# Prompt attention in a hybrid decoder step: one stream of units per head, or two interleaved streams

## The diff under test

Only `prompt_attention` changes.

- A pair has 17 units instead of 18. Sixteen are of 128 queries, in two streams by turns: stream 0 takes query blocks 7, 7, 6, 6, 5, 5, 4, 4 (both heads of the pair), stream 1 takes 0, 0, 1, 1, 2, 2, 3, 3. The seventeenth does the last 16 queries of both heads, in two times 32 output rows (of which the first 16 columns are used).
- The loops over pairs are written out. PE's step u is: flips of u, values of u - 1, an output turn if a group of four units has ended three units earlier, one piece of the next pair's projections, scores of u + 2.
- The projections of a pair are twelve pieces, all in bank 7, one per step in the first twelve steps of the pair before; the first pair's twelve stand alone ahead of the units. Keys of both heads are one product of 128 columns. Weights, queries, keys and values have two buffers.
- In the value products of the sixteen units the flipped probabilities are stationary (128 columns) and the values move (64 columns); the output has queries on partitions. Four units (two heads, two query blocks) share bank 6. DVE multiplies the four by the reciprocals of the sums on the way out of PSUM, PE turns the result (two transposes), ACT copies it into `z`. The seventeenth unit keeps the old form and divides its probabilities.
- Stream 0's flips are copied by ACT (first four blocks) and DVE (the rest), stream 1's by DVE alone.
- SP loads the tables, then the weights of pairs 0 and 1, then stores the latent rows.

The core of the diff (added lines; helpers and the old lines are left out):

```diff
+            def unit(u):
+                p, n = divmod(u, UNITS)
+                if n == UNITS - 1:
+                    return p, 2, 0, NB, 0
+                s, k = n % 2, n // 2
+                return p, s, k, (NB - 1 - k // 2, k // 2)[s], k % 2
+            def base(u):
+                p, s, k, i, e = unit(u)
+                turn = (k + p) % 2
+                return (4 * turn, 2 + turn, 3 * (p % 2))[s]
...
+                    def piece(p, n):
+                        if n == 0:
+                            pe.wait_ge(g[f"pair_w{p % 2}"].sem, ...)
+                        if p or n:
+                            pe.wait_ge(g["proj_out"].sem, g["proj_out"].at(p * PIECES + n))
+                        if n < 9:
+                            at, c = TILES[n % 3]
+                            src, wt, m, k = (Z_KV, wk(p), slice(0, P), 2) if n < 3 else (Z_Q, wq(p), slice((n - 3) // 3 * P, (n - 3) // 3 * P + P), 3)
+                            for q in range(k):
+                                last = mm(ps[:, 7, 0:c], wt[:, q, m], z[:, src + q, at:at + c], ...)
+                        else:
+                            for i in range(4 * (n - 9), min(4 * (n - 9) + 4, NB + 1)):
...
+                    def values(u):
+                        p, s, k, i, e = unit(u)
+                        copied(pe, u)
...
+                        for kb in range(i + 1):
+                            if s < 2:
+                                at = HD * (2 * s + e)
+                                last = mm(ps[:, 6, at:at + HD], PT[s][k % 2][:, kb, :], V[p % 2][:, kb, HD * e:HD * e + HD], ...)
...
+                    def turn_out(u, pieces):
+                        pe.wait_ge(g["o_out"].sem, g["o_out"].at(groups(u + 1)))
+                        pe.wait_ge(g["proj_out"].sem, g["proj_out"].at(pieces))
+                        if u > 3:
+                            pe.wait_ge(g["values_out"].sem, g["values_out"].at(groups(u)))
+                        for s in range(2):
+                            last = nc.tensor.transpose(ps[:, 7, P * s:P * s + P], O[:, s, :, :]..., self.c("ident"))
...
+                    for n in range(PIECES):
+                        piece(0, n)
+                    scores(0)
+                    scores(1)
+                    for u in range(TOTAL + 3):
+                        if u < TOTAL:
+                            flip(u)
+                        if 1 <= u <= TOTAL:
+                            values(u - 1)
+                        if u >= 3 and u - 3 < TOTAL and group_end(u - 3):
+                            turn_out(u - 3, pieces_done(u))
+                        if u < TOTAL and u // UNITS + 1 < PAIRS and u % UNITS < PIECES:
+                            if u >= 3 and group_end(u - 3):
+                                pe.wait_ge(g["values_out"].sem, g["values_out"].at(groups(u - 2)))
+                            piece(u // UNITS + 1, u % UNITS)
+                        if u + 2 < TOTAL:
+                            scores(u + 2)
...  # ACT
+                    for to in (KT[0][64:96, 1, :], KT[1][64:96, 0, :], KT[1][64:96, 1, :]):
+                        nc.scalar.copy(to, KT[0][64:96, 0, :])
+                    for n in range(PIECES):
+                        piece_out(0, n)
+                    exp(0)
+                    exp(1)
+                    for u in range(TOTAL + 3):
+                        ... flip_a(u), group_out(u - 3), rest_out(u - 1), piece_out(next pair), exp(u + 2), sample_queries
...  # DVE
+                    def rest_probs(u):
+                        dve.wait_ge(g["s_exp"].sem, g["s_exp"].at(u + 1))
+                        link(nc.vector.reciprocal(rs_r[:, :], sum_r[:, :]))
+                        nc.vector.tensor_scalar(E_r[:, :], E_r[:, :], rs_r[:, :], None, ALU.mult).then_inc(g["probs"].sem, 1)
+                    def group_in(u):
+                        dve.wait_ge(g["s_exp"].sem, g["s_exp"].at(u + 1))
+                        link(nc.vector.reciprocal(rs[:, :], sums[:, k // 2 % 2, :]))
+                        dve.wait_ge(g["s_pv"].sem, g["s_pv"].at(u + 1))
...
+                        tt(O..., ps[:, 6, 0:4 * HD]..., rs..., ALU.mult).then_inc(g["o_out"].sem, 1)
...
+                    for u in range(TOTAL + 3):
+                        ... flip_v(u), group_in(u - 1), neg_max(u + 2), one of six rotate steps, rest_probs(u + 1)
```

More of the change, by code:

```diff
@@ L1596, in prompt_attention @@
[L1596 to L1610, removed]
+            E = [[sb(f"E{s}{q}", [P, (8, 4)[s] * P]) for q in range(2)] for s in range(2)]
@@ new lines, in by_act, with by_dve, copied, before_in_stream @@
+            def by_act(u):
+                return sum(unit(v)[1] != 1 for v in range(u))
+            def by_dve(u):
+                return sum(unit(v)[1] != 2 for v in range(u))
+            def copied(engine, u):
+                s = unit(u)[1]
+                if s != 1:
+                    engine.wait_ge(g["pt_out"].sem, g["pt_out"].at(by_act(u + 1)))
+                if s != 2:
+                    engine.wait_ge(g["flip_v"].sem, g["flip_v"].at(by_dve(u + 1)))
+            def before_in_stream(u):
+                p, s, k, i, e = unit(u)
+                v = u - 4 if s < 2 and k >= 2 else u - 5 if s < 2 else u - UNITS
+                return v if v >= 0 and s == unit(v)[1] else -1
@@ L1612, in prompt_attention, with group_end, groups @@
+            def group_end(u):
+                n = u % UNITS
+                return n < UNITS - 1 and n % 4 == 3
+            def groups(u):
+                return sum(group_end(v) for v in range(u))
             with nc.Block() as block:
@@ L1631, in scores @@
+                    def scores(u):
+                        p, s, k, i, e = unit(u)
                         if u == 0:
                             pe.wait_ge(g["kpe_done"].sem, g["kpe_done"].at(2))
[L1634 to L1637, removed]
+                        if u % UNITS == 0:
+                            pe.wait_ge(g["proj_out"].sem, g["proj_out"].at(p * PIECES + 9))
+                            pe.wait_ge(g["q_rot"].sem, g["q_rot"].at(2 * p + 2))
+                        for v in former(u):
+                            copied(pe, v)
+                        heads = ((e, slice(0, P), slice(i * P, i * P + P)),) if s < 2 else tuple((e, slice(REST * e, REST * e + REST), slice(LAST, LAST + REST)) for e in range(2))
@@ L1643, in scores @@
[L1643 to L1696, removed]
@@ L1698, in _ @@
                 @block.scalar
                 def _(act):
[L1700 to L1706, removed]
```

324 lines of the change are left out of this document (223 added, 101 removed).

## What the kernel has to compute

```
q      = rms_norm(zq) @ w_uq            # per head 64 plain + 32 rotary columns
c_kv   = rms_norm(zkv)                  # 256 latent columns, shared by the heads
s      = (q_nope . (c_kv @ w_uk) + q_pe . k_pe) * SM_SCALE   # causal
p      = softmax(s, over keys)
o_a    = p @ (c_kv @ w_uv)              # 64 columns per head
```

## Baseline

| | us |
|---|---|
| median of 3 runs | 3454.63 (3453.88 to 3455.72) |
| profiled execution, its own time | 3475.15 |
| its span | 3473.4 |
| prompt attention in it, 803.0 to 1254.1 | 451.1 |

### Profiler output for the unedited kernel

The page is one execution under the profiler, slowest core; times in us unless marked ns, Lnnn a source line. Parts: engine busy times, 40 slices in busy tenths (PEclk is TensorE's granted clock), DMA queues, the critical chain, the costliest instruction groups (busy, mean ns, idle before and its releaser), DMA issues. The chain is left out here.

```text
span 3473.4 us, 56271 instructions
## 1 busy us (share of the span) xinstructions
PE 2995.5 (86%) x24206; PEld 2644.7 (76%) x24206; DVE 1301.7 (37%) x1912; ACT 838.3 (24%) x1508; POOL 290.7 (8%) x239
## 2 busy tenths in 40 slices
PE   3997999986888879996699999999545999999995
PEld 3997888863555556563599999999324999999994
DVE  2143566533334334402433333333465333333333
ACT  2112444302333324301311111111222111111111
POOL 0222444310000013200000000000000000000000
PEclk8997999957888879988799999999777999999997
DMA  2110000001000026420111111111061111111111
GB/s 94 42 42 16 3 3 3 15 15 41 8 0 9 0 97 215 139 100 0 42 44 42 42 48 42 42 42 42 0 24 37 43 42 48 42 42 42 46 42 54
DMA packets 53491, 147.13 MB, mean 42 GB/s; under 512 B 21840, under 2 KB 22224, under 8 KB 52592
## 3 DMA queue, kind: packets, MB, share of 16 engines
q1 hardware_dynamic: 44144, 107.45, 11.1%
q0 software_dynamic: 9216, 37.75, 3.1%
HBM read 137.67 MB, written 7.51 MB: 42 GB/s over the span
## 5 line engine op out<-in xcount | busy, mean ns | idle before, releaser
L386 PE MATMUL ps<-h_ffn,mlp_split 128*128 128x362 f32 (+1 forms) x4608 | 768.6, 329 | 54.5 <-DVE mlp_split L555 54.5
L386 PEld LDWEIGHTS ps<-h_ffn,mlp_split 128*128 128x128 f32 x4608 | 766.0, 190 | 56.1 <-issue 56.1
L386 PE MATMUL ps<-mlp_u,mlp_split 128*128 128x362 f32 (+1 forms) x4608 | 768.1, 328 | 11.1 <-DVE mlp_u L567 11.1
L386 PEld LDWEIGHTS ps<-mlp_u,mlp_split 128*128 128x128 f32 x4608 | 761.1, 189 | 15.8 <-DVE mlp_u L567 15.8
L573 DVE TENSOR_TENSOR y<-y,ps 128x362 f32<-128x362 f32 (+1 forms) x384 | 181.3, 528 | 466.6 <-PE ps L386 466.6
L526 ACT CAST mlp_split<-mlp_raw 128x1024 fp32r<-128x1024 f32 x128 | 134.3, 1049 | 619.6 <-PE ps L386 608.0
L386 PE MATMUL ps<-h,in_split 128*128 128x362 f32 (+1 forms) x1440 | 241.8, 330 | 28.4 <-POOL in_split L447 28.4
L565 DVE TENSOR_TENSOR mlp_relu<-mlp_relu 128x1088 f32<-128x1088 f32 x64 | 82.7, 1293 | 489.4 <-ACT mlp_relu L539 489.4
L386 PEld LDWEIGHTS ps<-h,in_split 128*128 128x128 f32 x1440 | 241.5, 189 | 29.2 <-issue 29.2
L539 ACT ACTIVATE mlp_relu<-ps 128x362 f32<-128x362 f32 (+1 forms) x192 | 77.0, 474 | 531.2 <-PE ps L386 531.2
L555 DVE TENSOR_TENSOR mlp_split<-mlp_raw,mlp_split 128x1024 fp32r<-128x1024 f32 x128 | 156.1, 1219 | 16.4 <-ACT mlp_split L526 10.5
(11 more groups left out here) (382 smaller groups left out, 3351.2 us busy)
## 6 DMA issues: line engine op xcount, KB each, us to landing
mlp_raw<-w_mlp_dram SPq DMA_DIRECT2D x128, 512.0 KB, 3.5
in_raw<-w_in_dram SPq DMA_DIRECT2D x20, 512.0 KB, 3.6
x<-x_dram SPq DMA_DIRECT2D x2, 4352.0 KB, 14.6
y_dram<-x SPq DMA_DIRECT2D x1, 4352.0 KB, 11.7
out_ring<-w_out_dram SPq DMA_DIRECT2D x8, 512.0 KB, 3.5
pa_w<-w_pair_dram SPq DMA_DIRECT2D x4, 640.0 KB, 4.1
pa_rope<-rope_dram SPq DMA_DIRECT2D x1, 1088.0 KB, 6.3
ckv_dram<-z SPq DMA_DIRECT2D x1, 1088.0 KB, 8.5
```

Of the source, the lines that this page charges most:

```text
L386: last = self.nc.tensor.matmul(out, w[:, a, k, m], rhs[:, b, rk, at:at + c], start=(start and n == 0), stop=(stop and n == 2))
```

## A guess before measuring

PE was taken as the bound, losing time to waits and a 0.85 clock. Stage: 53 + 4.9 + 291.8 + 2.5 + 10 = 362 against 451 us, 89 less, so 3366 from the 3454.63 median; range 3320 to 3415.

## On the chip

Faster: a run takes 3.1% less time than it did.

The changed kernel takes 3348.02 us (median of 4 runs, 3340.15 to 3353.24) against 3454.26 for the kernel before in the same comparison: ratio 0.9691 [0.9678, 0.9704], 106 us less. Measured again, with other runs of the kernel before, it took 3349.57, ratio 0.9671 [0.9652, 0.9691]. The prediction was 3366.

What follows compares the result with a forecast made beforehand.

Steps and rivals of the forecast that it cites:

- stage start to first scores: First pair's twelve projection pieces, alone and sharing one bank: first scores between 847 and 864, taken as 856, 53 us.
- a pair: Each of the first three pairs: units 49.4, last queries 4.5, projections 20.0, stalls 2.7 and 2.4, together 79.0 us.
- the last pair: Fourth pair, without projection pieces: 49.4 + 4.5 + 2.4 + 1.0 = 57.3 us.
- piece waits a pair: Projection pieces behind an output turn wait for ACT's two copies from the same bank: 0.9 us, three times per pair.
- rest unit's stall: PE's flips of the last 16 queries wait for normalising queued on DVE behind the next pair's first maximum: 2.4 us.
- falls of the clock in the steps: Clock losses at the ends of pairs and in the last pair: 10 us, between 0 and 40.
- rival 2: Copies or exponentials still come late, so the 50.9 us of PE waits come back: 3417 us; chance 0.08.
- rival 1: PE bound, but the granted clock stays at 0.85, costing 48 us in place of 10: 3404 us; chance 0.17.
- rival 3: Value products with 128-column loads and short moves keep PE at clock 0.50, making it slower: 3619 us; chance 0.06.
- 0.1 for the change of kind: PE loses 0.1 us whenever it switches between kinds of product, such as flips, values or projection pieces.
- no gain on PE: Value passes with probabilities stationary stay at 0.113 us each, because the 128-column load sets the time.
- about 1.0 in all: Last pair's steps before 7- and 8-block units, without pieces: softmax comes late for PE, about 1.0 us in total.

Runs made afterwards that it cites:

- one_ahead: Changed kernel with each engine back in the old order (scores of the next unit, flips, values, then piece), all other parts kept: 3468.71 us, ratio 1.0035.
- rest_early: Changed kernel with the last 16 queries' division on DVE ahead of the next pair's first maximum instead of behind it: 3338.23 us, ratio 0.9645.
- one_ahead_piece: As one_ahead, but with the output turn and the next pair's projection piece between a unit's flips and its values: 3421.51 us, ratio 0.9899.
- after_again: Second profile run of the unmodified changed kernel: 3349.57 us, ratio 0.9671 to the kernel before; stage 338.1 us at granted clock 0.91.
- first_banks: Changed kernel with the first pair's twelve projection pieces in six banks by turns instead of one: 3332.2 us, ratio 0.9635.
- all_three: Changed kernel with the edits of rest_early and first_banks, plus the output turn behind its step's scores: 3311.44 us, ratio 0.9577.
- v_stationary: Changed kernel with the sixteen units' value products in the old form, values stationary and flipped probabilities moving: 3359.24 us, ratio 0.9713.

## Looking back

### Why the prediction held

By its own steps, kernel after against the text:

| step | predicted | measured |
|---|---|---|
| stage start to first scores | 53 (847 to 864) | 44.2 (846.0) |
| first scores to first flips | 4.9 | 5.0 |
| a pair (measured: with the clock's losses) | 79.0 | 75.9, 77.4 |
| the last pair | 57.3 | 51.4 |
| piece waits a pair | 2.7 | 2.3 (6.8 in three) |
| rest unit's stall | 2.4 each | 2.36 each |
| falls of the clock in the steps | 10 | up to 9 |
| stage | 362 | 329.6 |

The pairs are read from the flips of the last 16 queries, at 920.26 (above) and here:

```profile
996.14 1.04 PE L1745 MATMUL ps<-const,pa_Er 64*128 64x64 f32 x9 [2.36 <-DVE pa_Er L1924]
1073.49 0.76 PE L1745 MATMUL ps<-const,pa_Er 64*128 64x64 f32 x9 [2.36 <-DVE pa_Er L1924]
1124.85 0.77 PE L1745 MATMUL ps<-const,pa_Er 64*128 64x64 f32 x9 [2.08 <-DVE pa_Er L1924]
```

The clock's 9 is an estimate: between the pairs and at the end some 19 us of the stage passed at the lower level (the length of the last four stretches shown first, by twice their distance from 1.00), and at most half of these are lost, less where PE had nothing to do.

*Mechanism.* "The waits stay" (rival 2) is out: 50.9 us became none. The old order (one_ahead) cost 119 with its waits and its lower clock, where rival 2 had asked 50.9 for the waits alone. "The clock stays as it is" (rival 1) is out: 0.93 for the stage, 1.00 in the steps. "The clock drops for good" (rival 3) is out: stretches of 67 and 69 us with value products of the new form stayed at 1.00. The Trainium skill ("TensorE: Matmul & The Clock Gate", Part 4: PE-mode transpose), which spoke for that rival, says that the upper level doesn't engage for transposes. Flips stand in every one of those steps and did no harm, but they are some 10 of 65 us of PE's time there, so this is no test of the page; nor are the 5.1 of 10 us of the earlier trace rows, beside other products, and "the trace disagrees" was too much.

*The mis-sized terms.* The stage came out 32 us shorter than the sum (24 in its second profile).

1. "0.1 for the change of kind", 20 us in all. In the earlier trace rows it can be read only behind value products that load 64 columns (in front of them PE waited), and I carried it to every change. Between loads of 128 columns it is nothing: 881.73, 881.95 and 883.46 above follow each other at the pace of the passes. The form with values stationary shows it again, 0.26 a unit. So "no gain on PE" from stationary probabilities was right for the pass (fourteen took 1.51, 0.108 each, against 0.113) and wrong for the unit. The size of the term fits rest_early too, whose pair had neither stall nor fall of the clock: 72.6 and 2.4 are 75.0, 4.0 less than 79.0.
2. The first pair, 9 us (5 in the second profile, whose first scores came 48.2 us after the stage's start). The clock rose near 825, with the first query piece (near 831, with the fourth, in the second profile), between the two cases that I had priced (847 and 864); and the first piece was out of its bank 13.2 after the stage's start, where I had 15 to 16.
3. The last pair, 5.9: "about 1.0 in all" of late softmax came to 0.2 (L1743 behind pa_E, less the 2.4 of the first flips), 0.8 less. The other 5 I put down to the changes of kind of point 1, with scores among them: seven products took 881.73 - 880.20 = 1.53, and 7 x 0.213 + 0.13 had made it 1.62.

*Why the whole missed by 18 when the stage missed by 32.* In the profile's own terms the forecast was 3386, and the profiled execution after took 3347.2: 39 less, 32 of it in this stage and 6.5 in the others. I had then taken off the 20.5 us by which the profiled execution before stood above its median, and the one after stands at its median; 39 less 20.5 is the 18. That offset was no part of the stage (451.6 again in the second profile, which stood 6.2 above its median), so taking it off was right; but why the medians give 106 to 109 where the stage shows 113 to 121.5 less stays open. That the whole came out closer than its largest term is luck: every mis-sized term erred to the same side, and what made up for them was no term of the sum.

*Not foreseen:* that the pair's end costs its clock with the stall and not with its narrow products. The prediction named both as "places where it falls"; dividing early removed the stall alone, and the fall went.

### What to carry to other kernels

On an engine with one queue in order, put another unit's work between a product and the product that needs its copied result; here nothing of the gain was left without that order, and the parts that shorten other engines' work paid only inside it. Count the waits before removing work: with all of them gone the clock rose and PE's busy time fell too; with half of them gone (one_ahead_piece) it did not. Then look at the seams, the first fill and the ends of the rounds: 38 of the 147 us won here in the end lay in three places, each an instruction that stood in the wrong place of a queue or a bank that need not have been shared.

### What the hardware showed that was not expected

- A run of value products that load 64 columns, between runs that load 128, cost 0.26 us more than the form that loads 128, whether it had 2 passes or 16; between runs that all load 128 columns (881.73 to 883.46) there was no cost beside the passes.
- The granted clock rose in a broken run. From 815 to 825 in the kernel after PE was busy for 7.97 of 10 us at 0.50; the clock then rose, and from 830 to 840 it was 1.00 with 7.81 of 10 busy, with a gap behind each piece. In the second profile it rose near 831, likewise between gaps. The rise that I knew from the earlier trace rows followed an unbroken run.
- A stall of 2.36 us between pairs went with a fall to 0.76 and 0.66 in the stretch around it; the same products without the stall kept 1.00. A stall of that length does not always cost the clock: the 2.37 us in front of a stage's first flips went with a fall in after_again, first_banks and all_three (0.79 over 8 us in each) and with none in the first profile of the kernel after, in rest_early and in v_stationary.
- A PE that is nearly always busy can stay at the lower level: in one_ahead_piece the granted clock was 0.50 from 1093 to 1153, with PE busy for 52 of the 60 us.
